# The last stage written out tile by tile, with each tile's norm two tiles ahead of its close

## What was changed

The loop over pairs of tiles becomes a plain Python loop over 10 tiles, so that every instruction of the stage is written out, and the tile numbers and waits are constants. In the order of `walk`, norm(t+2) now stands ahead of close(t) and behind the second half of gate(t). The rows `x` have three places (XB) with a semaphore each; the load of tile t+3 waits for the add of close(t). Three loads go out at the start, the third ahead of the final gain. `xn` lies in the idle buffer `m_x`. The square of the norm writes its unused elementwise result into `xn` instead of `sig`, and waits for the transposes that read that place last. On ScalarE the sigmoid stands in `close` and no longer in `gate`. Waits for a count of zero are left out.

```diff
-def stage_ple(core, w_gate, ahead):
+def stage_ple(core, w_gate, ahead, spare):
+    XB = 3
-        x = sb("l_x", [P, 2, D])
-        xn = sb("l_xn", [P, 2, D])
+        x = sb("l_x", [P, XB, D])
+        xn = spare[:, :, :].rearrange("p k c -> p (k c)").rearrange("p (b d) -> p b d", b=2)
+        x_in = core.sems("l_s_x_in", XB)
...
-            with loop(0, H - 1) as i:
-                for b in range(2):
-                    gate(i, b, 0)
-                    turn(i + b, 1 - b)
-                    gate(i, b, 1)
-                    close(i, b)
-                    norm(i + 1, b)
...
+            for t in range(NT):
+                gate(t, 0)
+                if t + 1 < NT:
+                    turn(t + 1)
+                gate(t, 1)
+                if t + 2 < NT:
+                    norm(t + 2)
+                close(t)
...
-            def load(i, b):
-                rows = ds(i * 2 * P + b * P, P)
-                sp.wait_ge(S2["res"][b], i)
-                sp.wait_ge(S2["tr"][b], i)
-                sp.dma_start(x[:, b, :], core.x_res[rows, :]).then_inc(S2["x_in"][b], 16)
...
+            def load(t):
+                if t >= XB:
+                    sp.wait_ge(S2["res"][(t - XB) % 2], (t - XB) // 2 + 1)
+                sp.dma_start(x[:, t % XB, :], core.x_res[rows(t), :]).then_inc(x_in[t % XB], 16)
...
+            load(0)
             sp.dma_start(g1[:, :], io["g_ple"].partition_broadcast(P)).then_inc(S["gain_in"], 16)
-            load(0, 1)
+            load(1)
+            load(2)
             sp.dma_start(g2[:, :], io["g_final"].partition_broadcast(P)).then_inc(S["final_gain_in"], 16)
-            with sp.Fori(0, H - 1) as i:
-                for b in range(2):
-                    load(i + 1, b)
-                    store(i, b)
+            for t in range(NT):
+                if t + XB < NT:
+                    load(t + XB)
+                store(t)
...
-            def norm(i, b):
-                act.wait_ge(S2["x_in"][b], i * 16 + 16)
-
-                act.activation(sig[:, b, :], x[:, b, :], ACT.Square, accum_out=st[:, b, 0:1]).then_inc(S2["sq"][b], 1)
+            def norm(t):
+                b, i = t % 2, t // 2
+                act.wait_ge(x_in[t % XB], 16 * (t // XB) + 16)
+                if i:
+                    act.wait_ge(S2["tr"][b], i)
+                act.activation(xn[:, b, :], x[:, t % XB, :], ACT.Square, accum_out=st[:, b, 0:1]).then_inc(S2["sq"][b], 1)
...
-            def gate(i, b, half):
-                if half == 0:
-                    return
+            def close(t):
+                b, i = t % 2, t // 2
                 act.wait_ge(S2["gate"][b], i + 1)
-                act.wait_ge(S2["rt"][b], i + 1)
-                act.activation(sig[:, b, :].rearrange("p (a n) -> p a n", a=2), ps[:, gate_bank(b):gate_bank(b) + 2, :], ACT.Sigmoid).then_inc(S2["sig"][b], 1)
+                if i:
+                    act.wait_ge(S2["rt2"][b], i)
+                act.activation(sig[:, b, :].rearrange("p (a n) -> p a n", a=2), ps[:, gate_bank(b):gate_bank(b) + 2, :], ACT.Sigmoid
+                               ).then_inc(S2["sig"][b], 1)
...
-            stage_ple(core, w_ple_gate, ahead)
+            stage_ple(core, w_ple_gate, ahead, x_ahead)
```

More of the change, by code:

```diff
@@ L2231, in stage_ple @@
         S = {n: core.sem("l_s_" + n) for n in ("gain_in", "final_gain_in")}
-        S2 = {n: core.sems("l_s_" + n, 2) for n in "x_in sq ms rt xn tr hi lo gate sig mul res sq2 ms2 rt2 y out".split()}
+        x_in = core.sems("l_s_x_in", XB)
+        S2 = {n: core.sems("l_s_" + n, 2) for n in "sq ms rt xn tr hi lo gate sig mul res sq2 ms2 rt2 y out".split()}
         c1 = [Chain(core.sem(f"l_chain_a{b}"), 1 + NEWTON) for b in range(2)]
@@ L2239, in stage_ple, with walk @@
         PRODUCT_BANKS = (5, 6, 7)
-        H = NT // 2
+        rows = lambda t: slice(t * P, (t + 1) * P)
         block = mem.enter_context(nc.Block())
-        def walk(norm, turn, product, gate, close, loop):
-            norm(0, 0)
+        def walk(norm, turn, product, gate, close):
+            norm(0)
             product(range(ahead.EARLY, NT - 3))
-            turn(0, 0)
-            norm(0, 1)
+            turn(0)
+            norm(1)
             product(range(NT - 3, NT))
-            with loop(0, H - 1) as i:
-                for b in range(2):
-                    gate(i, b, 0)
-                    turn(i + b, 1 - b)
-                    gate(i, b, 1)
-                    close(i, b)
-                    norm(i + 1, b)
[L2258 to L2264, removed]
+            for t in range(NT):
[6 more added lines that the diff above has]
+                close(t)
         def skip(*_):
@@ L2270, in _, with store, turn @@
         def _(sp):
-            def load(i, b):
-                rows = ds(i * 2 * P + b * P, P)
-                sp.wait_ge(S2["res"][b], i)
-                sp.wait_ge(S2["tr"][b], i)
-                sp.dma_start(x[:, b, :], core.x_res[rows, :]).then_inc(S2["x_in"][b], 16)
[L2277 to L2281, removed]
+            def load(t):
+                if t >= XB:
+                    sp.wait_ge(S2["res"][(t - XB) % 2], (t - XB) // 2 + 1)
+                sp.dma_start(x[:, t % XB, :], core.x_res[rows(t), :]).then_inc(x_in[t % XB], 16)
+            def store(t):
+                sp.wait_ge(S2["y"][t % 2], t // 2 + 1)
+                sp.dma_start(io["out"][rows(t), :], y[:, t % 2, :]).then_inc(S2["out"][t % 2], 16)
+            load(0)
             sp.dma_start(g1[:, :], io["g_ple"].partition_broadcast(P)).then_inc(S["gain_in"], 16)
-            load(0, 1)
+            load(1)
+            load(2)
             sp.dma_start(g2[:, :], io["g_final"].partition_broadcast(P)).then_inc(S["final_gain_in"], 16)
-            with sp.Fori(0, H - 1) as i:
-                for b in range(2):
-                    load(i + 1, b)
-                    store(i, b)
+            for t in range(NT):
+                if t + XB < NT:
+                    load(t + XB)
+                store(t)
             for b in range(2):
-                store(H - 1, b)
-            for b in range(2):
-                sp.wait_ge(S2["out"][b], 16 * H)
+                sp.wait_ge(S2["out"][b], 16 * (NT // 2))
         @block.tensor
         def _(pe):
-            def turn(i, b):
+            def turn(t):
+                b, i = t % 2, t // 2
                 pe.wait_ge(S2["xn"][b], i + 1)
-                pe.wait_ge(S2["lo"][1 - b], i + b)
+                if t:
+                    pe.wait_ge(S2["lo"][1 - b], (t - 1) // 2 + 1)
                 for n, ks in enumerate(tbanks):
@@ L2307, in product, with gate @@
                     ahead.make(pe, t, PRODUCT_BANKS)
-            def gate(i, b, half):
+            def gate(t, half):
+                b, i = t % 2, t // 2
                 if half == 0:
                     pe.wait_ge(S2["lo"][b], i + 1)
-                    if b:
+                    if t == 1:
                         pe.wait_ge(ahead.read, 2 * NT)
-                    pe.wait_ge(S2["sig"][b], i)
+                    if i:
+                        pe.wait_ge(S2["sig"][b], i)
                 cols = slice(half * 512, (half + 1) * 512)
@@ L2320, in gate, with turn @@
                     last.then_inc(S2["gate"][b], 1)
-            walk(skip, turn, product, gate, skip, pe.Fori)
+            walk(skip, turn, product, gate, skip)
         @block.scalar
         def _(act):
-            def norm(i, b):
-                act.wait_ge(S2["x_in"][b], i * 16 + 16)
-                act.activation(sig[:, b, :], x[:, b, :], ACT.Square, accum_out=st[:, b, 0:1]).then_inc(S2["sq"][b], 1)
+            def norm(t):
+                b, i = t % 2, t // 2
+                act.wait_ge(x_in[t % XB], 16 * (t // XB) + 16)
+                if i:
+                    act.wait_ge(S2["tr"][b], i)
+                act.activation(xn[:, b, :], x[:, t % XB, :], ACT.Square, accum_out=st[:, b, 0:1]).then_inc(S2["sq"][b], 1)
                 act.wait_ge(S2["ms"][b], i + 1)
                 act.activation(st[:, b, 2:3], st[:, b, 1:2], ACT.Sqrt).then_inc(S2["rt"][b], 1)
-            def turn(i, b):
+            def turn(t):
+                b, i = t % 2, t // 2
                 act.wait_ge(S2["tr"][b], i + 1)
-                act.wait_ge(S2["gate"][b], i)
+                if i:
+                    act.wait_ge(S2["gate"][b], i)
                 for n, ks in enumerate(tbanks):
@@ L2339, in turn, with product @@
                 ins.then_inc(S2["hi"][b], 1)
-            def gate(i, b, half):
-                if half == 0:
-                    return
+            def product(tiles):
+                for t in tiles:
+                    ahead.keep(act, t, PRODUCT_BANKS)
+            def close(t):
+                b, i = t % 2, t // 2
                 act.wait_ge(S2["gate"][b], i + 1)
-                act.wait_ge(S2["rt"][b], i + 1)
```

(34 more changed lines are left out.)

## What the kernel has to compute

```
x = x + sigmoid(rms_norm(x, g_ple) @ w_ple_gate) * (p @ w_ple_proj)   # inside the layer
return rms_norm(x, g_final)                                            # trunk
rms_norm(x, g) = x * rsqrt(mean(x*x, axis=-1) + 1e-6) * g
```

## Baseline

| | |
|---|---|
| profiled execution | 2476.66 us |
| its span, first to last instruction | 2475.1 us |
| median of 3 runs | 2477.1 us |
| TensorE busy | 2202.5 us (89%), mean granted clock 0.944 |
| VectorE busy | 901.7 us (36%) |
| ScalarE busy | 654.7 us (26%) |
| last stage, first load issued | 2258.47 us |
| last stage, first gate matmul | 2277.78 us |

### Profiler output for the unedited kernel

The page is one execution under the profiler, slowest core; times in us unless marked ns, Lnnn a source line. Parts: engine busy times, 40 slices in busy tenths (PEclk is TensorE's granted clock), DMA queues, the critical chain, the costliest instruction groups (busy, mean ns, idle before and its releaser), DMA issues. The chain is left out here.

```text
span 2475.1 us, 34081 instructions
## 1 busy us (share of the span) xinstructions
PE 2202.5 (89%) x14162; PEld 1941.4 (78%) x14162; DVE 901.7 (36%) x1643; ACT 654.7 (26%) x1187; POOL 179.8 (7%) x258
## 2 busy tenths in 40 slices
PE   5995978999999997799973999999999999999776
PEld 5995864555788776788862999999999999996554
DVE  4203654444385785533376111111111111113344
ACT  4210224554333433333311111111111111114333
POOL 0111110000000000010000000000011000000000
PEclk9998988999999998999885999999999999999888
DMA  3212311111313314533216677777777677671111
GB/s 137 97 65 86 107 57 28 22 22 22 122 56 103 99 64 137 171 122 124 102 43 238 223 238 265 243 249 265 257 243 255 234 252 262 227 245 50 51 51 51
DMA packets 195815, 352.05 MB, mean 142 GB/s; under 512 B 21440, under 2 KB 72768, under 8 KB 194272
## 3 DMA queue, kind: packets, MB, share of 16 engines
q1 hardware_dynamic: 177296, 286.24, 33.9%
q0 software_dynamic: 18384, 63.84, 8.0%
HBM read 295.57 MB, written 54.44 MB: 141 GB/s over the span
## 5 line engine op out<-in xcount | busy, mean ns | idle before, releaser
L2068 PE MATMUL ps<-e_x,e_raw 128*128 128x160 f32 x4096 | 560.4, 300 | 0.0
L2068 PEld LDWEIGHTS ps<-e_x,e_raw 128*128 128x128 f32 x4096 | 558.0, 191 | 0.5
L2068 PE MATMUL ps<-e_h,e_raw 128*128 128x160 f32 x2048 | 296.8, 300 | 0.0
L2068 PEld LDWEIGHTS ps<-e_h,e_raw 128*128 128x128 f32 x2048 | 281.6, 191 | 0.9
L2173 ACT ACTIVATE aff_hidden<-ps 128x160 f32<-128x160 f32 x128 | 38.8, 303 | 495.0 <-PE ps L2068 495.0
L158 PE MATMUL ps<-act_hi,w_hi 128*128 128x512 f32 (+1 forms) x384 | 144.6, 376 | 6.3 <-DVE w_lo L308 4.3
L2193 DVE TENSOR_TENSOR aff_hidden<-ps,aff_hidden 128x160 f32<-128x160 f32 x128 | 41.6, 325 | 285.2 <-ACT aff_hidden L2173 285.2
L868 PE MATMUL ps<-a_p,v_ones 128*128 128x512 f32 (+1 forms) x288 | 140.2, 569 | 0.0
L159 PE MATMUL ps<-act_lo,w_hi 128*128 128x512 f32 (+1 forms) x384 | 138.8, 361 | 0.0
L160 PE MATMUL ps<-act_hi,w_lo 128*128 128x512 f32 (+1 forms) x384 | 138.4, 360 | 0.0
L2201 DVE TENSOR_SCALAR e_y_s<-ps,gate_s 128x256 f32<-128x256 f32 x64 | 30.9, 483 | 272.5 <-PE ps L2118 272.5
(11 more groups left out here) (282 smaller groups left out, 3754.9 us busy)
## 6 DMA issues: line engine op xcount, KB each, us to landing
e_raw<-in_w_gate_e SPq DMA_DIRECT2D x32, 2048.0 KB, 7.9
e_raw<-in_w_up_e SPq DMA_DIRECT2D x32, 2048.0 KB, 12.2
e_raw<-in_w_down_e SPq DMA_DIRECT2D x32, 2048.0 KB, 8.5
w_raw<-in_w_blk SPq DMA_DIRECT2D x10, 1024.0 KB, 5.0
w_raw<-fm_scratch SPq DMA_DIRECT2D x80, 128.0 KB, 3.8
w_raw<-in_w_blk SPq DMA_DIRECT2D x16, 512.0 KB, 4.9
fm_scratch<-gate_out POOLq DMA_DIRECT2D x32, 256.0 KB, 2.3
tm_scratch<-m_x POOLq DMA_DIRECT2D x50, 128.0 KB, 2.0
```

What stands on the lines that cost most here:

```text
L2068: last = pe.matmul(ps[:, bank, 0:CAP], raw[slot][:, k, cols], src[:, k, :], start=(k == 0), stop=(k == KT - 1))
```

## Timing with the edit

Faster: a run takes 2.8% less time than it did.

The changed kernel takes 2406.7 us in the median of 4 runs (2405.31 to 2408.89), against 2477.11 us (2476.11 to 2477.94) for the kernel before. The ratio is 0.9717, with a 95% interval of 0.9700 to 0.9734. The forecast was 2409.2 us, 2.5 us too much, and its range began at 2407.0, so the median lies 0.3 us under its low end. The profiled execution took 2406.52 us, 70.14 less than the one before.

A forecast was written before the change was run, and what follows sets the result against it. The last stage was taken as bound by a ring through close and norm. Profiled 2476.66 us less 67.85 over eight periods gives 2408.8; with 0.44 for the runs' median, 2409.2 us, other terms 0; range 2407.0 to 2415.0.

The forecast's parts named there:

- The bound: Last stage: a ring through all of close and norm, once per tile, 20.26 us each; norm(t+2) ahead of close(t) removes it.
- The period of 11.78 us: Last stage: TensorE's time per tile without waits, 48 gate matmuls of 0.227 us plus a turn of 0.88 us.
- 49 us of hole and 19 of clock: Last stage: split of the 67.85 us saved into TensorE's waits for `xn` and its slow clock.
- The next ring: Last stage: the remaining path through VectorE and ScalarE takes about 11.5 us per tile, under TensorE's 11.78.
- Rival A: Last stage: the ring of VectorE and ScalarE becomes the bound; 2415 us, or 2426 with two table loads more; chance 6%.
- Table loads: ScalarE, last stage: 1.28 us each, no drain of 1.38 us counted; with it some 18 us longer.
- The rows: Last stage: loads into the third place stay hidden, by 0.4 us at norm's square and 1.0 more before the mean; cost 0.
- The start, taken at 0: Start of last stage: the third load might delay the first norm by 0 to 3.2 us; 0 was taken.
- A sign of being wrong: Start of last stage: the forecast is wrong if the first gate starts more than 1 us from 2277.8.
- The end, "unchanged": End of last stage: the tail of 12 us behind the tenth sigmoid stays as it was.
- The range: Whole kernel: 2407.0 to 2415.0 us for 8 in 10; the forecast's own range was 2407.5 to 2411.5.

## Afterwards

### Why the prediction was right, and where it was off

- **The bound.** It named the ring through close and norm, and the order as what breaks it. Shown by the old order put back: all of the gain goes with it. The third place gives nothing by itself, but the new order can't run without it.
- **The period of 11.78 us.** Measured 94.32 / 8 = 11.79. The pitch and the cost of a turn came from the one tile of the old trace that had no hole, and that tile is the model of all others after.
- **49 us of hole and 19 of clock.** Measured 48.0 and 19.9.
- **The next ring.** The sum gave 11.5 us. The rows give 2311.95 - 2300.69 = 11.26 for VectorE, from multiply to the end of `xn`, and 2310.95 - 2299.63 + 0.02 = 11.34 for ScalarE. The joins of 0.03 were mis-sized in sign: on VectorE an instruction whose inputs are ready starts some 0.07 us ahead of the end of the one before it, as L2382 at 2308.08 behind L2397's end at 2308.15. Rival A was thus farther off, by 0.45 us per tile and not 0.3; the kernel with the large extra multiply put it at 0.55.
- **Table loads.** The load stands ahead of the wait for the gate, as assumed. At 2309.67 it ends at 2310.95, and the sigmoid's row puts the 0.48 us up to 2311.44 down to TensorE. And in the kernel with the large extra multiply, where this ring is the bound, the load at 2299.68 ends 0.02 us ahead of the sigmoid at 2300.98, which waits for nothing. A drain of 1.38 us, which "ScalarE: Activation LUTs", section "What ACT_TABLE_LOAD costs", of the Trainium skill adds to each change of table, has no room in either. The measurement decides; leaving it out was right.
- **The rows.** Cover of 0.4 us at the square: in the first period rows made ScalarE wait 0.38 us, in the others not, and TensorE never felt it.
- **The start, taken at 0.** It took 1.51 us more. The third load was the cause that I had named, and it isn't needed: the rows were as late with it held back, and in time with it in the second profile of the same kernel. The step that failed is that I gave this term to the third load, when the time of the first landing differs between executions of one kernel; the cause of that stays open.
- **A sign of being wrong came up.** The first gate was to start within 1 us of 2277.8, and it started at 2275.44, 2.3 us early: 3.81 from the stages ahead, less 1.51 for the late rows. The sign hung on stages that the change doesn't touch; in the second profile the first gate starts at 2277.31, with the same instructions.

```profile
2275.44 0.79 PE L158 MATMUL ps<-w_ple_gate_hi,l_th 128*128 128x512 f32 x1
```

- **The end, "unchanged".** 0.32 us shorter. It is not the order's: with the old order written out the tail is 2477.5 - 2465.91 = 11.6 us too. The last scaling ends 8.52 us behind the sigmoid in both profiles (2471.65 and 2401.57), so the 0.32 lies behind it, at the store. That the written-out queue has no loop to leave would fit, but was not tested.
- **The range.** Its low end was set as if the stages ahead of the change repeated to a few tenths. Three runs within 1 us suggested it, and later runs of the kernel before spread from 2472.3 to 2480.0. In the profiled execution the miss is made up of 3.8 us earlier at the entry, 1.5 later at the start and 0.3 shorter at the end; for the other three runs there is no such account. That these partly cancel, and that the median lies 0.3 us outside the range and not farther in or out, is luck: the same kernel's median was 2408.03 us on another occasion, inside the range.

### What to carry to other kernels

When an engine waits once per tile for a chain on two others, ask which part of that chain the next tile needs, and put it ahead of the part that only ends the current tile. Price the period from a tile of the old trace that did not wait, and add the second ring, instruction by instruction, to see how soon the next bound comes. Take the spread of unchanged stages from more than a few runs before a range gets narrower than it.

### What was not expected of the hardware

- The clock can fall behind a short wait, and the length of the wait doesn't tell when. At the start of the stage, waits of 2.65 us (third load held back), 2.64 (hole filled) and 2.46 (old order) were followed, 1.5 to 2 us after the work went on, by a window of 2 us at 0.50, while 2.56 us in the profile of after left it at 1.00. In the old order the holes of about 6 us brought it down every time.
- The same first load, 512 KB, took 3.4 or 4.9 us with the same instructions. The cause stays open; neither the number of places by itself nor the third load is it, and a part of the chip or its session in it isn't ruled out.
